# Reordering weight splits around GELU and the convolutions, and one extra matmul ahead of a low-rank product

### What does this kernel compute?

```python
def rwkv7_mixer(...):           # part of each hybrid layer
    ...
    w = -jax.nn.softplus(-(w0 + jnp.tanh(wd) @ w2)) - 0.5
    a = jax.nn.sigmoid(a0 + ad @ a2)
    g = jax.nn.sigmoid(gd) @ g2
    ...

def hybrid_layer(...):          # called twice
    ...
    u_act, u_gate = jnp.split(x @ ffn_w_up, 2, axis=-1)
    hid = jax.nn.gelu(causal_depthwise_conv(u_act, ffn_conv_w, ffn_conv_b), approximate=False) * u_gate
    x = layer_norm(DEEPNORM_ALPHA * x + hid @ ffn_w_down, ln2_g, ln2_b)
    return x

def recurrent_mixer(h, ...):    # called once
    gate_branch = jax.nn.gelu(jnp.einsum("bsd,dw->bsw", h, w_y) + b_y)
    xr = jnp.einsum("bsd,dw->bsw", h, w_in) + b_in
    xr = causal_depthwise_conv_2(xr, conv_w, conv_b)
    xr = rg_lru(xr, w_a, b_a, w_x, b_x, lam)
    return jnp.einsum("bsw,wd->bsd", xr * gate_branch, w_out) + b_out
```

### Which lines change?

1. Ahead of the low-rank product TensorE does one more matmul of two constants, 128x128 by 128x512 in float32, into a bank that is written over afterwards.
2. The hand-placed load of the ScalarE table ahead of tanh and sigmoid goes away; the compiler places what loads are needed.
3. VectorE makes the low part of the low-rank weights (`refill(pl, C_UP + 1)`) ahead of that of the inputs (`ll`).
4. In the feed-forward part the split of the next gate chunk moves: on ScalarE ahead of the GELU, on VectorE ahead of the product that makes `hf`.
5. In the recurrent mixer the splits of weights move ahead of the convolutions that they followed, and those of the convolved tiles are divided otherwise.

```diff
             def lora(L, pl):
+                pe.wait_ge(up_act, L * 6 + 1)
+                pe.matmul(aux[4][:], const("ident"), cst[:, 0:S], start=True, stop=True)
                 pe.wait_ge(lo_done, pl.chunk(C_LORA) + 1)
                 pe.wait_ge(ll_ready, L * 2 + 2)
...
-                act.preload_act_table_set(SIG_TANH)
                 act.activation(wag[0:64, 0, :], wag[0:64, 0, :], ACT.Tanh)
                 act.activation(wag[:, 1, :], wag[:, 1, :], ACT.Sigmoid).then_inc(wag_ready, 1)
...
-                        if g == i == 0 and not ahead:
+                        if early_chunks:
+                            pass
+                        elif g == i == 0:
                             rest(pl, up + 1)
+                        else:
+                            done(pl, up + 1, i)
                         act.wait_ge(conv_done, t + 1)
                         act.activation(gel[:], cv[:], ACT.Gelu, bias=vec("conv_b", 8 * g + i))\
                            .then_inc(gel_ready, 1)
-                        if not early_chunks and not g == i == 0:
-                            done(pl, up + 1, i)
...
-            for m in CONV_ORDER[0:4]:
-                conv_hi(m)
+            conv_hi(2)
+            conv_hi(3)
             done(pl, C_IN, 3)
             conv_input(6)
-            conv_hi(4)
+            conv_hi(0)
+            conv_hi(1)
             done(pl, C_IN + 1, 3)
             conv_input(7)
+            conv_hi(4)
             conv_hi(5)
...
                 rope_head(0)
+                refill(pl, C_UP + 1)
                 for j in range(2):
                     dve.wait_ge(lh_ready, L * 2 + j + 1)
                     low(ll[:, j, :], wag[:, j, :], lh[:, j, :], ll_ready)
-                refill(pl, C_UP + 1)
...
-                        if g == i == 0 and not ahead:
+                        if early_chunks:
+                            pass
+                        elif g == i == 0:
                             rest(pl, up + 1)
+                        else:
+                            prepare(pl.chunk(up + 1, i) + 2, 1)
                         dve.wait_ge(pe_chunk, pl.chunk(up + 1, i) + 1)
                         dve.wait_ge(hidl_ready, t)
                         dve.wait_ge(gel_ready, t + 1)
...
                             tt(hf[:, 0, :], gel[:], src[:], MUL).then_inc(bank_free[1], 1)
-                        if not early_chunks and not g == i == 0:
-                            prepare(pl.chunk(up + 1, i) + 2, 1)
                         mod_product(0, i, 1)
                     hidden_lo(tiles - 1)
...
+            refill(pl, C_IN, 2)
             convs(2, 3)
-            refill(pl, C_IN, 2)
+            refill(pl, C_IN + 1, 2)
             convs(0, 1)
-            refill(pl, C_IN + 1, 2)
-            for m in CONV_ORDER[0:4]:
-                conv_lo(m)
+            conv_lo(2)
+            conv_lo(3)
+            refill(pl, C_IN, 3)
+            conv_lo(0)
+            conv_lo(1)
             convs(4)
-            refill(pl, C_IN, 3)
+            refill(pl, C_IN + 1, 3)
             convs(5)
-            refill(pl, C_IN + 1, 3)
             conv_lo(4)
             conv_lo(5)
+            refill(pl, C_AX)
             convs(6, 7)
-            refill(pl, C_AX)
```

### Where does the old version spend its time?

The page is one execution under the profiler, slowest core; times in us unless marked ns, Lnnn a source line. Parts: engine busy times, 40 slices in busy tenths (PEclk is TensorE's granted clock), DMA queues, the critical chain, the costliest instruction groups (busy, mean ns, idle before and its releaser), DMA issues.

```text
span 2307.5 us, 35343 instructions
## 1 busy us (share of the span) xinstructions
PE 2272.2 (98%) x13198; PEld 1823.2 (79%) x13198; DVE 1441.4 (62%) x1984; ACT 1047.3 (45%) x1643; POOL 266.7 (12%) x201
## 2 busy tenths in 40 slices
PE   9999999999999999999999999999999999999998
PEld 7777777888887777767888887777888888888886
DVE  4678687666567678678666568676344357543443
ACT  5667255333346658245333247955233245432332
POOL 0042110000033032101000023210000012000002
PEclk9999999999999999999999999999999999999999
DMA  4210014655532210014555532223322221322322
GB/s 167 85 62 29 30 47 164 197 190 195 174 104 88 91 64 29 30 47 156 191 192 196 178 109 82 92 92 102 100 92 99 95 96 62 103 97 95 100 91 91
DMA packets 68800, 248.36 MB, mean 108 GB/s; under 512 B 7633, under 2 KB 8145, under 8 KB 68689
## 3 DMA queue, kind: packets, MB, share of 16 engines
q1 hardware_dynamic: 68688, 246.86, 32.3%
HBM read 244.73 MB, written 2.10 MB: 107 GB/s over the span
## 4 chain that ended last, share of the span: by engine, by line
PE 87%; DVE 6%; ACT 4%; issue 2%; DMA 1%; POOL 0%; SPq 0%; ACTq 0%; DVEq 0%
PE dense L697 24%; PE dense L699 23%; PE dense L698 23%; PE aux L697 2%; PE aux L698 2%; PE aux L699 2%; ACT wh L1622 1%; PE aux L1097 1%; DVE wl L2525 1%; PE aux L1115 1%; PE aux L1218 1%; PE aux L1229 1%; PE aux L1085 1%; PE aux L1314 1%; PE dense L726 1%
## 5 line engine op out<-in xcount | busy, mean ns | idle before, releaser
L1622 ACT ACTIVATE wh<-raw 128x1024 fp32r<-128x1024 f32 x334 | 353.9, 1059 | 804.3 <-PE dense L699 791.6
L2525 DVE TENSOR_TENSOR wl<-raw,wh 128x1024 fp32r<-128x1024 f32 x334 | 415.9, 1245 | 376.8 <-ACT wh L1622 374.5
L697 PE MATMUL dense<-xh,wh 128*128 128x512 f32 x1600 | 638.2, 399 | 1.9 <-DVE xl L2560 0.7
L699 PE MATMUL dense<-xh,wl 128*128 128x512 f32 x1600 | 623.4, 390 | 0.0
L698 PE MATMUL dense<-xl,wh 128*128 128x512 f32 x1600 | 623.0, 389 | 0.0
L697 PE MATMUL dense<-hidh,wh 128*128 128x512 f32 x928 | 362.2, 390 | 1.1 <-ACT nt L2393 0.8
L697 PEld LDWEIGHTS dense<-xh,wh 128*128 128x128 f32 x1600 | 300.7, 188 | 79.1 <-issue 10.8
L698 PE MATMUL dense<-hidl,wh 128*128 128x512 f32 x928 | 361.1, 389 | 0.0
L699 PE MATMUL dense<-hidh,wl 128*128 128x512 f32 x928 | 361.1, 389 | 0.0
L698 PEld LDWEIGHTS dense<-xl,wh 128*128 128x128 f32 x1600 | 300.6, 188 | 64.8 <-issue 5.3
L699 PEld LDWEIGHTS dense<-xh,wl 128*128 128x128 f32 x1600 | 300.4, 188 | 63.2
(11 more groups left out here) (476 smaller groups left out, 2816.2 us busy)
## 6 DMA issues: line engine op xcount, KB each, us to landing
raw<-stream SPq DMA_DIRECT2D x362, 512.0 KB, 3.4
mraw<-mod_stream SPq DMA_DIRECT2D x96, 512.0 KB, 4.3
x<-x_t SPq DMA_DIRECT2D x4, 512.0 KB, 6.3
y_t<-x SPq DMA_DIRECT2D x8, 256.0 KB, 2.0
cst<-consts SPq DMA_DIRECT2D x1, 997.0 KB, 9.9
band<-bands SPq DMA_DIRECT2D x1, 576.0 KB, 4.4
cond<-c_rows SPq DMA_DIRECT2D x1, 512.0 KB, 10.8
pv_next<-vecs SPq DMA_DIRECT2D x3, 82.5 KB, 4.6
```

The costliest lines, as they stand in the source:

```text
L697: pe.matmul(o, a, h, start=first, stop=False)
L699: return pe.matmul(o, b, h, start=False, stop=last)
L1622: act.activation(wh[:, slot].rearrange("p k m -> p (k m)"), raw[:, slot, :], ACT.Copy).then_inc(hi_done, 1)
L2525: tt(wl[:, slot].rearrange("p k m -> p (k m)"), raw[:, slot, :], wh[:, slot].rearrange("p k m -> p (k m)").bitcast(F32), SUB)\
```

### What were the times without the change?

| | |
|---|---|
| time before, median of 3 runs | 2309.7 us (2309.32 to 2309.84) |
| profiled execution: its time / its span | 2309.32 us / 2307.5 us |
| TensorE matmuls, busy | 2272.2 us, 98% of the span |
| VectorE busy | 1441.4 us, 62% |
| ScalarE busy | 1047.3 us, 45% |
| granted TensorE clock, mean | 0.999 |
| TensorE busy, 400 to 700 us (feed-forward, layer 0) | 300.0 of 300 us |
| TensorE busy, 1430 to 1470 us (convolutions of the mixer) | 39.98 of 40 us |
| matmul ahead of the low-rank product in layer 1, start / first low-rank matmul, start | 782.78 us / 783.10 us |

### Faster or slower?

Run time went up by 0.55%.

The kernel became slower: 2322.1 us (median of 5 runs, 2320.93 to 2323.37) against 2309.7 us (median of 5 runs, 2309.32 to 2311.63), a ratio of 1.0055 (95% interval 1.0045 to 1.0066). The forecast was 2316.0 us, with a range up to 2320.0. The direction was right; the loss is about twice the one that was worked out.

A forecast was written before the change was run, and what follows sets the result against it. TensorE, busy for 98% of the span, was taken to set the time. Feed-forward 2.0 + 2.8, added matmul 1.8, less 0.3 at the convolutions, gave 6.3 us more: 2316.0 us, range 2312.3 to 2320.0.

The forecast's parts named there:

- The loss at the ends of the feed-forward groups: Feed-forward group ends: late `hidl` delays the first down product, 2.0 us over four groups of eight, 2.8 us over two of six.
- The table load "should stay one": ScalarE ahead of tanh and sigmoid: still one table load; a second would add 1.28 us per layer, partly under the matmul.
- The matmul covers the later inputs: Low-rank product: the inputs' low parts come later, but the added matmul covers that, so no further loss was counted.
- The price of the added matmul: Ahead of the low-rank product: the added matmul takes about 0.9 us, 1.8 us for two layers.
- The gain of 0.3 us in the mixer: Around the convolutions of the recurrent mixer: the earlier splits may close gaps of 0.3 us, taken off the sum.
- The way to no change: Late `hidl` absorbed, hidden waits gone, only the matmul paid: near 2310 us; chance of staying within 0.2% 0.23.

### Why was the prediction right in its direction and too small in its size?

The forecast put TensorE's loss at 6.3 us, in a range that ended 10.3 us above the kernel before; 12.4 us were measured. Two of its steps failed: a gain of 0.3 us in the recurrent mixer, where the profile shows a loss of 3.6 us, and a table load that "should stay one", where two were made. With either one undone alone the median was 2319.5 or 2319.4 us, inside the range.

- **The loss at the ends of the feed-forward groups: right, and somewhat smaller.** The step was that the product with the gate, moved behind the split of the next weights, makes the low part of the last hidden tile late for the first down product, 0.5 us in groups of eight and 1.4 us in groups of six, 4.8 us in all, and that nothing takes it up. The 1.4 us is the delay of the low part; the 0.2 us that it had to spare before were not taken off, which would have left about 1.2 us. The matmul starts show 0.35 us in a group of eight and 1.3 us in one of six, 4.05 us in all in the profiled execution, and with the feed-forward part alone put back exactly that went, to 0.0 us.
- **The table load "should stay one": wrong.** Without the hand-placed load the compiled kernel loads one table ahead of tanh and another ahead of sigmoid, 1.28 us each, in both layers. The forecast had a price for this case, 1.28 us per layer, partly under the added matmul, but gave no reason against it and kept it out of the sum. The load that was removed had named one set of functions for both. The Trainium skill, in "ScalarE: Activation LUTs", section "Table sets: the hidden batching unit", lists tanh under the set of exp and under the set of sigmoid, and advises to batch calls by set. The Trainium skill, in "ScalarE: Activation LUTs", section "What ACT_TABLE_LOAD costs", puts a load at about 1283 ns, and the trace agrees with 1.28 us.
- **"The matmul covers the later inputs": wrong with two loads.** With the second load the weights' high part comes late, and the inputs' low part, moved behind the weights' split on VectorE, ends 0.75 us after the added matmul does. The low-rank product loses 1.85 us per layer instead of 0.9, or 3.45 us where the clock falls behind it. Either part undone by itself, the load or the order on VectorE, brings it to 0.83 us; so with one load the step would have held.
- **The price of the added matmul: right only in part.** It was put at 0.9 us per layer. Where the inputs are ready it costs 0.83 us. In the kernel as changed it ran inside a wait: without it the kernel took 2326.2 us, 4.0 us more (3.1 us more than the median of all 24 runs of the changed kernel), and in its profiled execution layer 1's product lost 1.87 us, as much as with the matmul where the clock did not fall, while in layer 0 TensorE waited 1.7 us and then ran at half clock for 6.8 us.
- **The gain of 0.3 us in the mixer: wrong, by the largest single step.** The forecast saw that the earlier splits close gaps ahead of the first gate products, and they do: about 0.5 us came back there. It didn't follow the last moved line, the split of the weights that come two chunks after the first gate chunk, now ahead of the last two convolutions. VectorE waits 1.99 us there for the high part of these weights, which ScalarE makes only behind its reading of the first gate banks (TensorE had left the slot before). So the convolutions end late, ScalarE waits 4.02 us for their result, and the gate banks that it should read next are free 2.1 us too late for TensorE. The stretch lost 3.6 us; with this one line put back it lost 0.17 us.
- **The clock: not in the forecast.** Behind the new waits TensorE's granted clock fell to 1.2 GHz in some executions, for 3.4 us at a time in the changed kernel's profile, and the fall at the low-rank product cost 1.6 us (3.45 us lost with it in layer 1, 1.87 us in other executions without it). Behind the wait of 2.1 us in the mixer it added only about 0.3 us, since at full clock TensorE waits for weights there instead, 1.3 us against 0.3 us.
- **The way to no change**, that late tiles are absorbed and hidden waits go, didn't come about: nothing behind a late matmul took the delay up.

The main cause of the measured 12.4 us is the sum of three things: the late hidden tile at the ends of the feed-forward groups (4.1 us in the trace), the second table load together with the inputs' low part behind the weights' split (2.0 us in the trace, and 1.6 us more where the clock fell), and one split of weights ahead of the last two convolutions (3.4 us). With the table load, the feed-forward order and that one split put back together the kernel took 2311.5 us, a ratio of 1.0005 to the kernel before (95% interval 0.9996 to 1.0015). In its trace the added matmul is what stays, 0.83 us per layer. That the forecast had the sign right rests on the feed-forward groups and the added matmul; the mixer, which it had with the other sign, was about as large as the first.

### What carries over to other kernels?

Where TensorE sets the time, ask of each instruction moved forward on another engine what it waits for, and not only how long it takes: an instruction that waits for another engine holds back all that stands behind it in its own engine's order, and the wait can come back to TensorE by way of that other engine. Here a split on VectorE waited 1.99 us for ScalarE, ScalarE then 4.02 us for VectorE, and TensorE 2.1 us for ScalarE. A moved operation is safe where the slack of what it pushes back is longer than its own time; the shortest slack, as at the end of the shortest group, decides. Before a hand-placed table load is taken out, look at which tables its following functions share, and count the loads again.

### What was not expected of the hardware?

- The granted clock fell to half after short waits of TensorE, but not after each. Behind the added matmul and a wait of 0.85 us it fell in one layer of the changed kernel's profiled execution and not in the other, and in neither layer with one split of the mixer or the feed-forward part put back. After a wait of 1.7 us, with the added matmul left out, it fell for 6.8 us in layer 0 and not at all in layer 1. After the wait of 2.1 us in the mixer it fell in two of the five profiled executions that had this wait. What tells these cases apart the runs don't show.
- The second table load follows the tanh at once: it starts at 782.23, the end of the tanh, and the sigmoid starts at 783.53, 1.93 us after the start of the tanh. With the hand-placed load put back, and so no load between the two, the sigmoid starts 0.54 us after the tanh (780.65 and 781.19), so the switch cost ScalarE 1.39 us. The Trainium skill, in "ScalarE: Activation LUTs", section "What ACT_TABLE_LOAD costs", puts a switch to a different set at about 2.66 us with a drain. Here the trace shows no more than the load and 0.1 us, and the measurement decides.
